# The first block's mixer rewritten head by head, with attention, convolutions and recurrence interleaved

**Profile.** How to read it: one execution, slowest core, us unless ns; L and a number is a source line. 1 busy time by engine, 2 the same in 40 slices (tenths; PEclk the granted TensorE clock), 3 DMA queues, 4 the chain that set the end, 5 groups by cost and what they waited for, 6 DMA issues and landing times.

```text
span 3410.3 us, 40919 instructions
## 1 busy us (share of the span) xinstructions
PE 3118.2 (91%) x16624; PEld 2649.2 (78%) x16624; DVE 2124.6 (62%) x2150; ACT 1582.6 (46%) x1622; POOL 0.6 (0%) x7
## 2 busy tenths in 40 slices
PE   7989978998999988999787997879999999999998
PEld 5879867886879877787676886757878887888886
DVE  4557566555557666555766458665477458557888
ACT  4444444444444443444533445324456346446775
POOL 0000000000000000000000000000000000000000
PEclk9989988999999988999798998989999999999999
DMA  5534323554544332454322552106477558547995
GB/s 204 192 145 173 124 99 108 177 191 152 188 170 157 136 112 75 176 188 160 119 75 97 193 185 100 64 26 249 176 278 271 184 210 314 213 176 273 356 347 221
DMA packets 84848, 601.23 MB, mean 176 GB/s; under 512 B 9408, under 2 KB 10176, under 8 KB 13120
## 3 DMA queue, kind: packets, MB, share of 16 engines
q1 hardware_dynamic: 80928, 586.75, 47.1%
q10 hardware_dynamic: 3744, 11.95, 1.0%
HBM read 597.61 MB, written 1.05 MB: 176 GB/s over the span
## 4 chain that ended last, share of the span: by engine, by line
PE 80%; DVE 12%; ACT 5%; issue 2%; DMA 1%; ACTq 0%; DVEq 0%; SPq 0%
PE actb L491 46%; PE acc L491 20%; PE dveb L491 11%; DVE wl L1571 3%; ACT wh L1099 2%; PE dveb L575 1%; DVE mix L1852 1%; PE dveb L607 1%; PE dveb L650 1%; ACT mix L1383 1%; DVE mix L2027 0%; DVE mix L2214 0%; DVE mix L2098 0%; DVE x L1616 0%; DVE ht L1630 0%
## 5 line engine op out<-in xcount | busy, mean ns | idle before, releaser
L1571 DVE TENSOR_TENSOR wl<-raw,wh 128x2048 fp32r<-128x2048 f32 x407 | 931.4, 2290 | 650.8 <-ACT wh L1099 648.3
L491 PE MATMUL actb<-wh,x 128*128 128x512 f32 (+1 forms) x3504 | 1039.3, 376 | 11.9 <-DVE wl L1571 11.3
L1099 ACT ACTIVATE wh<-raw 128x2048 fp32r<-128x2048 f32 x407 | 777.1, 1912 | 550.5 <-PE acc L491 288.5
L491 PEld LDWEIGHTS actb<-wh,x 128*128 128x128 f32 x3504 | 646.2, 189 | 132.8 <-DVE wl L1571 11.9
L491 PE MATMUL acc<-wh,x2m 128*128 128x512 f32 x2104 | 691.0, 399 | 14.7 <-DVE wl L1571 7.4
L491 PE MATMUL actb<-wl,x 128*128 128x512 f32 (+1 forms) x1752 | 657.3, 375 | 0.0
L491 PEld LDWEIGHTS acc<-wh,x2m 128*128 128x128 f32 x2104 | 397.7, 189 | 98.1 <-issue 15.3
L1571 DVE TENSOR_TENSOR wl<-mix,wh 128x2048 fp32r<-128x2048 f32 x150 | 343.8, 2292 | 175.1 <-ACT wh L1099 172.0
L491 PE MATMUL acc<-wl,x2m 128*128 128x512 f32 x1052 | 412.1, 392 | 0.0
L491 PEld LDWEIGHTS actb<-wl,x 128*128 128x128 f32 x1752 | 332.1, 190 | 58.9 <-issue 0.5
L1099 ACT ACTIVATE wh<-mix 128x2048 fp32r<-128x2048 f32 x150 | 287.4, 1916 | 176.0 <-PE acc L491 90.8
(11 more groups left out here) (330 smaller groups left out, 2886.3 us busy)
## 6 DMA issues: line engine op xcount, KB each, us to landing
raw<-stream SPq DMA_DIRECT2D x293, 1024.0 KB, 4.8
mix<-experts SPq DMA_DIRECT2D x150, 1024.0 KB, 4.8
raw<-experts SPq DMA_DIRECT2D x114, 1024.0 KB, 4.8
gain<-rows_w ACTq DMA_DIRECT2D x16, 512.0 KB, 3.4
mix<-const ACTq DMA_DIRECT2D x1, 1216.0 KB, 5.2
ht<-x_t SPq DMA_DIRECT2D x1, 1024.0 KB, 4.8
mix<-gmlp_w ACTq DMA_DIRECT2D x2, 512.0 KB, 4.7
out<-ht SPq DMA_DIRECT2D x2, 512.0 KB, 2.7
```

The lines of the kernel that those rows point to most:

```text
L491: return pe.matmul(out, lhs, rhs, start=start, stop=stop, skip_group_check=True)
L1099: go(wh[:, d * SLAB:(d + 1) * SLAB], raw_at(m), ACT.Copy).then_inc(S["hi_done"], c.one("hi_done"))
L1571: TT(wl[:, d:d + SLAB], raw_at(m), asf(wh[:, d:d + SLAB]), ALU.subtract).then_inc(S["lo_done"], c.one("lo_done"))
```

**Starting point.**

| | before |
|---|---|
| median of 3 runs | 3412.16 us (3411.44 to 3413.06) |
| profiled execution, its time | 3412.07 us |
| its span in the profile | 3410.3 us |
| TensorE busy | 3118.2 us (91%) |
| VectorE busy | 2124.6 us (62%) |
| ScalarE busy | 1582.6 us (46%) |
| chain that ended last | TensorE 80%, VectorE 12%, ScalarE 5%, issue 2%, DMA 1% |

**Computes.**

```python
u = rmsnorm(h, mix_norm)
z = u @ w_in                       # m_qk, m_v, m_o, m_i, m_f, a_q, a_k, a_v, g_m, g_a
m_qk = silu(causal_dwconv(m_qk, m_conv_w, m_conv_b))        # 4 taps
...
hm = mlstm_chunkwise(mq, mk, mv, ig, lf)                    # 4 heads of 256: num / max(|den|, exp(-m))
hm = sigmoid(m_o) * head_rmsnorm(hm, m_out_norm)
aq = head_rmsnorm(a_q, a_q_norm)                            # 16 query heads of 64
ak = head_rmsnorm(a_k, a_k_norm)                            # 4 key heads of 64
ha = swa_gqa_sinks(aq, ak, a_v, a_sinks)                    # window of 128, sinks in the softmax
merged = sigmoid(g_m) * (hm @ w_branch_m) + sigmoid(g_a) * (ha @ w_branch_a)
h = h + merged @ w_out
```

**Change tried.** The mixer's list is rewritten on all three engines. The keys, the first queries and the values of attention come first. Then each of four passes handles one head of the recurrence (two convolved slabs, values, output gate) and one key head of attention (four query heads, two blocks), with the softmax and the head norm of one pass finished in the next. The queries are no longer normed: their gain is multiplied into the keys, and the reciprocal root of their sum of squares, taken per token by small matmuls, scales the scores. The recurrence's numerators are computed with tokens on partitions, so that denominator and head norm are one number per partition; each head is then transposed on TensorE. The first tap of a convolution moves from VectorE to ScalarE. The high part of a head is written by ScalarE and the low part by VectorE. The number of slabs stays. The core of the diff, with the lines that it takes out of the three lists left out (they stand in the kernel above):

```diff
@@ -68,15 +68,21 @@
+GATES_A = ((0,), (1,), (), (2, 3))
 def layer1_stream(l):
     s = ffn_stream([("ffn1_w_gate", "ffn1_w_up", "ffn1_w_down", (l,))])
-    s += cols("w_in", (l,), QK0, 8) + cols("w_in", (l,), V0, 4)
-    s += cols("w_in", (l,), AQ0, 4) + cols("w_in", (l,), AK0, 1) + cols("w_in", (l,), AV0, 1)
-    for i in range(M_HEADS + 2):
-        if 1 <= i <= M_HEADS:
-            s += cols("w_in", (l,), O0 + WIDE * (i - 1), 1)
-        if i < M_HEADS:
-            s += cols("w_in", (l,), GM0 + WIDE * i, 1) + cols("w_in", (l,), GA0 + WIDE * i, 1)
+    def w_in(*firsts):
+        return [("w_in", (l,), "cols", first) for first in firsts]
+    s += w_in(AK0, AQ0, AV0)
+    for i in range(M_HEADS):
+        q, k, v, o, gm = (at + WIDE * i for at in (QK0, QK0 + M_HEADS * WIDE, V0, O0, GM0))
+        s += w_in(q, k) + (w_in(AQ0 + WIDE * (i + 1)) if i < 3 else []) + w_in(v, o, gm)
+        s += w_in(*(GA0 + WIDE * j for j in GATES_A[i]))
...
+                def query_sums(bank, g):
+                    pe.wait_ge(S["sqa_ready"], c.next("sqa_ready"))
+                    o = (g + 1) % 2 * 512
+                    for b in range(2):
+                        for t in range(2):
+                            m = mm(bank[:, 4 * b + 2 * t:4 * b + 2 * t + 2], sqa[:, o + t * T + b * P:o + t * T + (b + 1) * P],
+                                   con[:, CONST["blk"][0]:CONST["blk"][0] + P:HEAD], True, True)
+                    return m
...
+                def turn1(g, b):
+                    pe.wait_ge(S["as_p"], c.next("as_p"))
+                    sc = gain[:, b * 1024:b * 1024 + 4 * (b + 1) * P].rearrange("p (h k) -> p h k", h=4)
+                    for kb in range(b + 1):
+                        for hh in range(4):
+                            m = pe.transpose(acc[:, 2 * b + kb, hh * P:(hh + 1) * P], sc[:, hh, kb * P:(kb + 1) * P], c1("ident"))
+                        m.then_inc(S["aT_full"], 1)
...
+                def head_turned(i, who):
+                    pe.wait_ge(S["hm_ready"], c.next("hm_ready"))
+                    bank = unit(who, "hm_split")
+                    for f in range(2):
+                        for b in range(2):
+                            m = pe.transpose(bank[:, f * T + b * P:f * T + (b + 1) * P],
+                                             hm[:, b * T + f * P:b * T + (f + 1) * P], c1("ident"))
+                    m.then_inc(S["t_full"], 1)
...
+                def numerators(i):
+                    pe.wait_ge(S["v_ready"], c.next("v_ready"))
+                    pe.wait_ge(S["s_ready"], c.next("s_ready"))
+                    s00, s01, s11 = (Sw[:, j * P:(j + 1) * P] for j in range(3))
+                    bank = unit("dve", "num_out")
+                    f = slice(i * T, (i + 1) * T)
+                    mm(bank[:, 0:T], s00, vtok[:, 0, f], True, True)
+                    mm(bank[:, T:2 * T], s01, vtok[:, 0, f], True, False)
+                    mm(bank[:, T:2 * T], s11, vtok[:, 1, f], False, True).then_inc(S["num_full"], 1)
+                    bank = unit("dve", "den_ready")
+                    mm(bank[:, 0:1], s00, ones[:, 0:1], True, True)
+                    mm(bank[:, 1:2], s01, ones[:, 0:1], True, False)
+                    m = mm(bank[:, 1:2], s11, ones[:, 0:1], False, True)
+                    if i + 1 < KV_HEADS:
+                        m = query_sums(bank[:, 8:16], i + 1)
+                    m.then_inc(S["dve_full"], 1)
+                project("act", "sqa_ready")
+                project("act", "sqa_ready")
+                pe.wait_ge(S["sqa_ready"], c.next("sqa_ready"))
+                project_tokens("act", "act_free")
+                bank = unit("act", "std_ready")
+                mm(bank, c1("blk"), sqa[:, 0:512], True, True).then_inc(S["act_full"], 1)
+                query_sums(unit("dve", "rq0_out"), 0).then_inc(S["rq_full"], 1)
+                for i in range(M_HEADS):
+                    assert c.get("dve_unit") % 2 == 0
                     project("dve", "conv_done")
+                    if i:
+                        turn1(i - 1, 0)
+                        turn1(i - 1, 1)
+                    project("dve", "conv_done")
+                    if i:
+                        assert c.get("act_unit") % 2 == HM_BANK[i - 1]
+                        head_turned(i - 1, "act")
+                        attend1(i - 1, 0)
+                        attend1(i - 1, 1)
+                    else:
                         pe.wait_ge(S["rows_ready"], c.next("rows_ready"))
                         bank = unit("act", "act_free")
                         for ch in range(2):
+                            pe.transpose(bank[:, ch * 4:ch * 4 + 4],
+                                         rows8[0:4, 7 * T + ch * P:7 * T + (ch + 1) * P], c1("ident", 4, 0, 4))
+                            m = pe.transpose(bank[:, 8 + ch * 4:8 + ch * 4 + 4],
+                                             mrow[0:4, T + ch * P:T + (ch + 1) * P], c1("ident", 4, 0, 4))
+                        m.then_inc(S["act_full"], 1)
+                    if i < 3:
+                        project("act", "sqa_ready")
+                    else:
+                        project_tokens("act", "v_ready")
+                    decay(i)
+                    if i == 0:
+                        pe.wait_ge(S["an_ready"], c.next("an_ready"))
+                        pe.wait_ge(S["aks_ready"], c.next("aks_ready"))
+                    scores1(i, 0)
+                    project_tokens("act", "v_ready" if i < 3 else "o_out")
+                    products(i)
+                    scores1(i, 1)
+                    if i < 3:
+                        project_tokens("act", "o_out")
+                    else:
+                        project("act", "o_out")
+                    numerators(i)
+                    if i < 3:
+                        project("act", "sg_ready")
+                    for j in GATES_A[i]:
+                        if j == 3:
+                            turn1(3, 0)
+                        project("act", "sg_ready")
+                c.add(("frees", "sg_ready"))
+                assert c.get("dve_unit") % 2 == HM_BANK[3]
+                head_turned(3, "dve")
+                turn1(3, 1)
                 for j in range(4):
+                    project("dve", "gated", x2mv, ready="hm_split" if j == 0 else None)
+                    if j == 0:
+                        attend1(3, 0)
+                        attend1(3, 1)
                 for j in range(4):
+                    project("dve", "gated", ready="ha_split" if j == 0 else None)
...
+                def tap(n, j, t):
+                    act.wait_ge(S["slab_used"], c.at("slab_used", n + 1))
+                    y = cacc[:, t * 512:(t + 1) * 512]
+                    for f in range(2):
+                        k = 2 * j + f
+                        last = go(y[:, f * T:(f + 1) * T], dveb[:, t, f * T:(f + 1) * T], ACT.Identity,
+                                  bias=prm("m_conv_b", l, k), scale=prm("m_conv_w", l, 48 + k))
+                    last.then_inc(S["tap_ready"], c.one("tap_ready"))
...
+                for i in range(M_HEADS):
+                    n = take()
+                    if i == 0:
+                        go(av, evac(nv), ACT.Copy).then_inc(S["act_free"], c.one("act_free"))
+                        s = stdbuf()
+                        go(s, bank_in(), ACT.Sqrt, bias=eps[:, 0:1], scale=1.0 / HEAD).then_inc(S["std_ready"], c.one("std_ready"))
+                        act.wait_ge(S["rq_full"], c.next("rq_full"))
+                        go(rq_std, dveb[:, 1, 0:8], ACT.Sqrt, bias=eps[:, 2:3]).then_inc(S["rq0_out"], c.one("rq0_out"))
+                    else:
+                        head_roots()
+                        go(rq_std, rq_sum, ACT.Sqrt, bias=eps[:, 2:3]).then_inc(S["rq_std"], c.one("rq_std"))
+                        open_gate()
+                        gate(gm(i - 1), evac(ng))
+                        for j, m in zip(GATES_A[i - 1], na):
+                            gate(ga(j), evac(m))
+                    ahead(n + 2)
+                    nk = take()
+                    tap(n, i, 0)
+                    if i:
+                        probs1(0)
+                        probs1(1)
+                    ahead(nk + 2)
+                    if i == 0:
+                        act.wait_ge(S["an_ready"], c.next("an_ready"))
+                        go(aks[0:HEAD, :], ak[HEAD:P, :], ACT.Copy)
+                        go(aks[HEAD:P, :], ak[0:HEAD, :], ACT.Copy).then_inc(S["aks_ready"], c.one("aks_ready"))
+                    n3 = take()
+                    tap(nk, M_HEADS + i, 1)
+                    conv_silu(i, 0)
+                    if i:
+                        head_hi(i - 1, actb[:, HM_BANK[i - 1], :])
+                        c.add("act_unit")
+                        out1(i - 1)
+                    else:
+                        go(gcol[:, 0:16], bank_in()[:, 0:16], ACT.Copy).then_inc(S["act_free"], c.one("act_free"))
```

(246 more changed lines are left out.)

333 lines of the change are left out of this document (129 added, 204 removed).

**Outcome.** Run time went down by 3.8%.

| | before | after |
|---|---|---|
| median | 3412.61 us (4 runs) | 3283.86 us (4 runs) |
| profiled execution's span | 3410.3 us | 3276.9 us |
| TensorE busy | 3118.2 us (91%) | 3053.5 us (93%) |
| VectorE busy | 2124.6 us (62%) | 2035.7 us (62%) |
| ScalarE busy | 1582.6 us (46%) | 1619.0 us (49%) |

The changed kernel takes 0.9619 of the time before (95% interval 0.9602 to 0.9635): 129 us less, about 64 per layer.

What follows compares the result with a forecast made beforehand. TensorE bounds the mixer: its remaining work makes 290 us against 339.4, 49 less per layer, 98 in all; with 14 us per layer left for waits, 70 are kept, giving 3342 us, range 3316 to 3384.

Steps and rivals of the forecast that it cites:

- What bounds the stage: First block's mixer: TensorE sets the pace at 290 us per layer; neither VectorE (225.7 us) nor ScalarE (147.8) should fill that.
- The allowance for waits: Mixer: 14 us per layer left for waits of longer mixed chains on in-order queues, weights split only two slabs ahead.
- short exposed tail: End of the mixer: the last head's attention still ends uncovered; counted within the 14 us per layer for waits.
- TensorE's work in attention: Attention stretch: 61.8 - 23.2 = 38.5 us at clock 0.81, about 32 us at the clock of the neighbours.
- The other terms: Rest of TensorE's mixer work: slabs 221 us, output rows 16, recurrence 14, plus 7 for transposes of heads and row sums.
- 38 slabs: Projections in one layer's mixer: 38 slabs at 5.81 us each make 221 us of TensorE work.
- the recurrence with transposes and sums: Recurrence stretch: 83.9 us less twelve slabs, 14 us, with 7 more allowed for transposes of heads and row sums.
- the 7 that I allowed for transposes and row sums: Recurrence: 7 us per layer of TensorE work added to its 14 for transposes of heads and row sums.
- Output rows: Last stretch of the mixer: 39.6 - 23.2 = 16 us of TensorE work beside four slabs.
- The other side: Mixer: TensorE stalls about 14 us per head in eight heads; 98 us regained, 112 lost, near 3426 us; slower: chance 0.06.

**Why the direction was right and the size was not.**

The main cause of the gain is placement: attention, recurrence and norms were laid between projections (one projection is one slab of weights, 48 matmuls), so that TensorE never waits for their chains in the mixer. It is busy 273.50 of 273.50 us, where it was idle 34.3 of 256.4 us in the middle stretches before. With nothing changed but the position of attention's instructions (one piece per head, no projection between), the kernel goes from 3283.86 back to 3365.94 us: 82 of the 129 us gained. Leaving attention out saves 102 us in the kernel before and 41 in the changed one.

Placement is not all of it. Layer 0's mixer became 65.9 us shorter: 34.3 us of TensorE's idle time and 31.6 of its busy time (305.1 to 273.5). With attention in one piece 33.9 us of idle time come back, but only 11.3 of busy time. A part of the rest is cheaper work: attention's scores take TensorE 15.8 us before, 7.4 in the changed kernel and still 7.0 with attention in one piece.

- **What bounds the stage: right.** The forecast said that TensorE would set the pace once the chains lay under slabs, and that neither VectorE nor ScalarE would fill the time. With 38 us of the old load put back on VectorE per layer, the kernel took 3283.43 us against 3283.86. In the changed order VectorE's relief is worth nothing by itself; in the order before it was not tried.
- **The allowance for waits: wrong.** I kept 14 us per layer for waits of the longer chains on in-order queues. Measured: none in the mixer of either layer (the last matmul of one piece meets the first of the next), apart from the wait for the second slab's low part at the very start, 3.8 us where the kernel before has 4.6. The last head's attention, for which I had expected a short exposed tail, is covered too. Twice 14 us is 28 of the 58 us by which the forecast of 3342 us missed.
- **TensorE's work in attention: wrong by 14 us per layer.** I took the 38.5 us that TensorE was busy in the old attention stretch beside four slabs at 5.81 us, scaled it by the stretch's mean granted clock of 0.81 to that of its neighbours, and put attention at 32 us. It is 18.1 (four heads at 4.5). This is another 28 us in two layers. The runs show three things that the scaling could not take out.

  First, the scores became cheaper, for which the forecast had no term. Both kernels have the same number of them, and at a granted clock of 1.00 eight records of the trace now take as long as four did (before, then after):

```profile
490.97 0.71 PE L491 MATMUL dveb<-mix 64*128 64x128 f32 x4
```

```profile
375.05 0.71 PE L502 MATMUL acc<-mix 64*128 64x128 f32 x8
```

  In layer 0 of the changed kernel all of these records start in pairs 7 ns apart; before, all but one start 0.11 us or more behind the one ahead. The new code lets heads on the lower and the upper 64 partitions alternate, where the old code took the two heads of one half first; that this is why they pair is not shown by a run of its own. Per layer the scores went from 15.8 us (13 when scaled like the rest) to 7.4, and they kept 7.0 when attention was put in one piece: about 6 of the 14 us.

  Second, the mean hid two levels of the clock: from 470 to 500 us, with slabs between, five-microsecond stretches stood at 0.78 to 1.00 (1.00 is 2.4 GHz), and short bursts behind waits later stood at 0.50 (1.2 GHz). A transposition group behind 2.37 us without work shows it in the kernel before, and a burst of products at full clock beside it (length, then busy us by engine; the clock is the third figure from the end):

```profile
505.20:506.90 1.70, 1.70 (x21) 1.41 (x20) 1.60 (x4) 0.00 (x0) 0.00 (x0) 1.00 1.01 429
511.20:513.10 1.90, 1.90 (x10) 1.57 (x10) 1.76 (x6) 0.00 (x0) 0.00 (x0) 0.50 0.00 0
```

  The 8 transposes of the second stretch took 1.97 us, 0.246 each; with projections around them 12 take 1.31 us, 0.109 each. The groups of transposes (L861, then L782) and value products (L491, then L502), first in the old attention stretch and then in the new mixer (busy us, mean ns; the old scores are the two groups of 64*128):

```profile
L861 PE MATMUL actb<-con,mix 128*128 128x128 f32 x48 | 10.5, 380 | 9.3 <-DVE mix L2052 9.3
L491 PE MATMUL dveb<-mix 64*128 64x256 f32 x32 | 10.1, 486 | 2.0 <-DVE mix L1967 2.0
L491 PE MATMUL dveb<-mix 128*64 128x128 f32 x96 | 10.1, 368 | 0.0
L491 PE MATMUL dveb<-mix 64*128 64x128 f32 x32 | 5.7, 298 | 3.4 <-DVE mix L1967 1.9 <-DVE x L1598 1.4
```

```profile
L502 PE MATMUL acc<-mix 128*64 128x128 f32 x96 | 6.3, 279 | 0.0
L782 PE MATMUL acc<-con,gain 128*128 128x128 f32 x48 | 6.1, 273 | 0.0
```

  Equal counts of transposes (x48) and value products (x96) fell from 20.6 to 12.4 us with no change in what they compute. With attention in one piece they took 23.8 us again, so here it is the position that counts. On the clock the Trainium skill says, in "TensorE: Matmul & The Clock Gate", Part 1, that the throttled state is the default and that activity releases it. The trace agrees, with 0.50 behind the wait that ends at 511.19 us and 1.00 between slabs.

  Third, the first slab of the old attention stretch, behind the wait for the last heads' norms, took 8.25 us at a granted clock of 0.68 (464 to 472 us) and not 5.81; I had counted the 2.4 us between as attention.

- **The other terms: right in their sum.** I forecast 221 us for 38 slabs and 21 for the recurrence with transposes and sums, 242 together; measured are 239.0, of which 19.9 are the recurrence (the rest is what remains of 273.5 after attention and output rows, with the first norms' small matmuls in it). By the matmuls, though, the stretch holds 37 slabs, since the first ends before 241.70 us, and 11 of them stand beside the recurrence where I took off twelve: the slabs were 5.8 us too high and the recurrence as much too low. With 20 us for the old recurrence, the 7 that I allowed for transposes and row sums were not needed on top. Output rows: 16 forecast, 16.4 measured.
- **The other side** (ScalarE and VectorE blocked on a head's chain before they split the next slab, 3426 us) did not occur: the chain of waits of a pass in the changed kernel holds no step of either engine.

How the 129 us divide: 61 are attention's, by the two kernels without it; up to 17 of them are the cheaper scores, an estimate from 15.8 and 7.4 us in each of two layers. Of the other 68, putting the recurrence's chain from decay row to numerators in one piece gives back 23 (some of it waits of attention that this makes later), and leaving the queries' norms out of the kernel before saves 7. The rest I read from the trace only: in layer 0 before, the two last heads' norms kept the chain off TensorE's slabs from 447.2 to 464.0 us, and the key norm with the swap of its halves from 349.3 to 358.3 us. After the change neither shows. That is up to 26 us per layer, 8.5 of them TensorE's own matmuls, 52 in all, more than the 38 that are left; how much each gives was not run, so the cause of these 38 us stays open. The pieces need not add up, since attention in one piece per head is a worse order (82 us given back) than that of the kernel before, where the steps of eight items overlap (61 us).

The Trainium skill, in "Perfetto Trace Analysis", Optimization Strategy, says that interleaving may help where a kernel has regimes in which the most-contended engine changes. The runs agree on the gain, with 102 us for attention mostly on its own and 41 for attention interleaved, but not on the condition: TensorE was the busiest engine in the old attention stretch too, 61.8 of 77.5 us against VectorE's 48.0.

**What to carry to other kernels.**

Where one engine has a long queue of independent work, put short dependent chains between its pieces, one step per piece, and price them afterwards by that engine's own instructions alone, at the clock that it has when it never waits. Don't scale the busy time of a stretch with waits by its mean clock: take the same form of instruction from a stretch without waits, and see whether a new order lets two matmuls run at once. Once the chains were covered, 38 us per layer more or less on an engine that had a third of the stage free changed nothing, so look for the position of the work before its amount.

**What the runs showed that I had not expected.**

- A stage of 273.5 us with three engines tied by semaphores at every slab ran without one visible gap on TensorE, although VectorE was 67% and ScalarE 61% busy, and had 0.7 us of gaps with VectorE at 81% (222.25 us).
- Besides its idle time, a wait cost TensorE the clock behind it: one head's value products took 2.81 us at 0.50 against 1.51 us at 1.00, and transposes 0.246 against 0.109 us each, once a head.
- Score matmuls of 64 rows, in an order that alternates between the two halves of the partitions, started in pairs: eight records in 0.71 us, where four took 0.71 before, both at a clock of 1.00.
